# Output stage: the squares of the LRU half are added over four pieces on VectorE before TensorE sums them

**Profiler page.** The page is one execution under the profiler, slowest core; times in us unless marked ns, Lnnn a source line. Parts: engine busy times, 40 slices in busy tenths (PEclk is TensorE's granted clock), DMA queues, the critical chain, the costliest instruction groups (busy, mean ns, idle before and its releaser), DMA issues. The chain is left out here.

```text
span 2646.2 us, 39071 instructions
## 1 busy us (share of the span) xinstructions
PE 2238.5 (85%) x11360; PEld 1774.4 (67%) x11361; DVE 1568.9 (59%) x2072; ACT 1160.9 (44%) x1606; POOL 1100.0 (42%) x923
## 2 busy tenths in 40 slices
PE   7499768999879998985699967999999999999920
PEld 2278646666658777874588856778877877777710
DVE  1331136666468777787444456765657587577649
ACT  2522246654134444343111115655556565566524
POOL 1522211111066666666332213644444464554545
PEclk9799989999979999987899978999999999999965
DMA  7877714345767878635344426786578697688648
GB/s 276 336 239 244 256 54 153 142 156 226 285 197 255 293 255 272 220 130 223 108 143 144 149 84 249 293 315 212 204 277 293 226 343 261 246 310 296 251 174 350
DMA packets 316061, 604.63 MB, mean 228 GB/s; under 512 B 19632, under 2 KB 142632, under 8 KB 310444
## 3 DMA queue, kind: packets, MB, share of 16 engines
q1 hardware_dynamic: 279132, 457.46, 49.0%
q0 software_dynamic: 27600, 112.21, 11.5%
q10 hardware_dynamic: 9216, 33.56, 3.1%
HBM read 456.36 MB, written 146.80 MB: 228 GB/s over the span
## 5 line engine op out<-in xcount | busy, mean ns | idle before, releaser
L2328 DVE TENSOR_TENSOR e_w_lo<-e_raw,e_w_hi 128x2048 fp32r<-128x2048 f32 x129 | 363.3, 2857 | 88.6 <-ACT e_w_hi L2263 88.5
L2263 ACT ACTIVATE e_w_hi<-e_raw 128x2048 fp32r<-128x2048 f32 x192 | 357.9, 1909 | 131.1 <-issue 70.2
L2228 POOL TENSOR_TENSOR e_w_lo<-e_raw,e_w_hi 128x2048 fp32r<-128x2048 f32 x63 | 316.2, 5042 | 162.6 <-ACT e_w_hi L2263 153.5
L1711 PE MATMUL fill_ps<-h_slice,fill_w 128*128 128x512 f32 x864 | 231.4, 416 | 0.0
L1283 POOL TENSOR_TENSOR keys<-keys,blocks 128x256 f32<-128x256 f32 x160 | 140.1, 896 | 146.2 <-PE h_bank L1648 127.1
L1711 PEld LDWEIGHTS fill_ps<-h_slice,fill_w 128*128 128x128 f32 x864 | 163.6, 197 | 43.1 <-issue 1.8
L2426 PE MATMUL e_gate_ps<-e_w_hi,e_x_hi 128*128 128x512 f32 x384 | 162.5, 423 | 15.7 <-issue 11.9
L2214 POOL COPY e_idx<-e_slots 128x1 int32 (+1 forms) x49 | 38.8, 792 | 300.3 <-DMA e_xrow<-xh,e_idx 300.3
L1648 PE MATMUL h_bank<-queries,keys 64*128 64x128 f32 x1536 | 119.2, 297 | 49.7 <-DVE score L1540 26.8
L2426 PE MATMUL e_gate_ps<-e_w_hi,e_x_lo 128*128 128x512 f32 x384 | 155.4, 405 | 0.0
L2426 PE MATMUL e_gate_ps<-e_w_lo,e_x_hi 128*128 128x512 f32 x384 | 154.7, 403 | 0.0
(11 more groups left out here) (388 smaller groups left out, 4969.6 us busy)
## 6 DMA issues: line engine op xcount, KB each, us to landing
e_raw<-in_expert_w_gate SPq DMA_DIRECT2D x128, 512.0 KB, 7.1
e_raw<-in_expert_w_up SPq DMA_DIRECT2D x128, 512.0 KB, 8.4
e_raw<-in_expert_w_down SPq DMA_DIRECT2D x64, 1024.0 KB, 7.0
h_slice<-hh SPq DMA_DIRECT2D x80, 512.0 KB, 5.6
fill_w<-w SPq DMA_DIRECT2D x36, 1024.0 KB, 6.3
ybuf<-e_y ACTq DMA_DIRECT2D x48, 512.0 KB, 6.8
hh<-h_st SPq DMA_DIRECT2D x32, 512.0 KB, 3.0
ybuf<-zeros SPq DMA_DIRECT2D x32, 512.0 KB, 5.4
```

Source lines behind the costliest of these rows:

```text
L1711: mm = pe.matmul(fill_ps[u % 2][:], f_w[u % 3][:, k, a, :], hs[:, k, b, :], start=(k == 0 and term == 0), stop=(k == KD - 1 and term == 2))
L2228: pool.tensor_tensor(w_lo[p][:], raw[p][:], w_hi[p][:].bitcast(F32), ALU.subtract).then_inc(lo_done[p], 1)
L2263: nc.scalar.activation(w_hi[p][:], raw[p][:], ACT.Copy).then_inc(hi_done[p], 1)
L2328: dve.tensor_tensor(w_lo[p][:], raw[p][:], w_hi[p][:].bitcast(F32), ALU.subtract).then_inc(lo_done[p], 1)
```

**Starting point.**

| | before |
|---|---|
| median of 3 runs | 2649.35 us (2649.12 to 2650.71) |
| the profiled execution's own time | 2647.94 us |
| its span | 2646.2 us |
| PE busy | 2238.5 us, 85% |
| DVE busy | 1568.9 us, 59% |
| ACT busy | 1160.9 us, 44% |
| POOL busy | 1100.0 us, 42% |
| mean granted TensorE clock | 0.912 |

**Reference program.**

```python
def rms_norm(x, w):
    xf = x.astype(jnp.float32)
    y = xf * lax.rsqrt(jnp.mean(xf * xf, axis=-1, keepdims=True) + NORM_EPS)
    return (y * w.astype(jnp.float32)).astype(x.dtype)
...
    lru = rms_norm(lru * jax.nn.gelu(y_lru.astype(f32)), norm_lru_w)
...
    merged = jnp.concatenate([lru, hg.reshape(bsz, seq, D_HGRN)], axis=-1).astype(h.dtype)
    return merged @ w_out
```

**Modification.** GpSimd's squares (`sq`, 128x512) are no longer read by TensorE. VectorE adds the four pieces of a tile into one (`sq_k`, 128x128) with a reduction that reads the pieces as the innermost axis, and TensorE sums that with one product of one column. The reduction for tile n + 1 stands in VectorE's queue between the scale-and-add of lru_ps and the addition of hg_ps of tile n; that of tile 0 stands ahead of the loop. GpSimd waits for the reduction, where it waited for the sum, before it writes a buffer of squares again.

```diff
+        sq_k = [sb(f"lru_sq_k{i}", [P, P]) for i in range(2)]
+        sq_added = sem("sq_added")
...
-                pool.wait_ge(sum_mm, pos(n - 1))
+                pool.wait_ge(sq_added, pos(n - 1))
                 pool.tensor_tensor(sq[r][:], m[r][:, 0:CT, :], m[r][:, 0:CT, :], ALU.mult).then_inc(sq_done, 1)
...
+            def add_squares(v, r):
+
+                dve.wait_ge(sq_done, v + 1)
+                dve.wait_ge(sum_mm, pos(v - 1))
+                dve.tensor_reduce(sq_k[r][:], sq[r][:].rearrange("p k n -> p n k"), AX, ALU.add).then_inc(sq_added, 1)
+
+            add_squares(0, 0)
...
                 dve.scalar_tensor_tensor(out=x2[r][:], in0=lru_ps[:], scalar=st[r][:, 1:2], in1=xr[r][:],
                                          op0=ALU.mult, op1=ALU.add).then_inc(acc, 1)
+                if not (isinstance(n, int) and n == TOK_TILES - 1):
+                    add_squares(n + 1, 1 - r)
                 dve.wait_ge(y_mm, n + 1)
                 dve.wait_ge(acc, n + 1)
                 dve.tensor_tensor(x2[r][:], x2[r][:], hg_ps[:], ALU.add).then_inc(x2_done, 1)
...
-                pe.wait_ge(sq_done, n + 1)
+                pe.wait_ge(sq_added, n + 1)
                 pe.wait_ge(lru_rms, n)
-                for k in range(CT):
-                    mm = pe.matmul(sum_ps[:, 0:1], sq[r][:, k, :], g["ones"][:, 0:1], start=(k == 0), stop=(k == CT - 1))
-                mm.then_inc(sum_mm, 1)
+                pe.matmul(sum_ps[:, 0:1], sq_k[r][:], g["ones"][:, 0:1], start=True, stop=True).then_inc(sum_mm, 1)
```

**Forecast.** The prediction took TensorE to bound the output stage, about 1296 to 1545 us. Its sum was 2649.4 - 10.9 (passes removed) - 4 (clock drops), with the reduction hidden: about 2634 us, range 2620 to 2642.

**Effect.** Run time went down by 1.1%.

| | before | after |
|---|---|---|
| median of 3 runs | 2649.35 us (2649.12 to 2650.71) | 2619.65 us (2614.91 to 2623.43) |
| the profiled execution's own time | 2647.94 us | 2623.43 us |
| its span | 2646.2 us | 2621.7 us |
| PE busy | 2238.5 us | 2216.0 us |
| DVE busy | 1568.9 us | 1584.0 us |

The ratio of the times is 0.9885, with a 95% interval of 0.9859 to 0.9912: the changed kernel is 29.7 us, or 1.1%, faster by the medians. The profiled execution of the changed kernel was the slowest of its three, so the two traces lie 24.5 us apart, and only these 24.5 us can be read from rows.

A forecast was written before the change was run, and what follows sets the result against it.

The forecast's parts named there:

- TensorE bounds the stage, so passes taken out are time gained: Output stage: six of eight PE passes removed per tile, 0.114 us each, 0.68 us a tile, 10.9 us over 16 tiles.
- The reduction on VectorE is hidden: Output stage: 0.68 us reduction per tile fits into DVE's 4.93 us idle before hg_ps ends, ready 6 us early.
- The clock term: Output stage: some clock drops, about 1.6 us each, vanish behind shorter narrow products; estimated 4 us, some 15 if all.
- The narrow stretch: Output stage: narrow products ahead of the clock drop were said to shorten from 3.2 to 2.5 us.
- The rival for a slower end: Output stage: reduction waits for late loaded tiles, DVE holds PE up, ending about 2662 us; chance of slower 0.03.

**Why the prediction was wrong.**

The forecast was 2634 us, with a range of 2620 to 2642; measured were 2619.65 us, 14.35 us below the forecast and 0.35 us below the range. The direction was right, and each term came with the sign that was forecast, but one term, the clock's, was far too small.

**TensorE bounds the stage, so passes taken out are time gained: held.** Six of the eight short passes by which TensorE summed one tile's squares were removed. The forecast gave 0.68 us a tile from a pass of 0.114 us. Tiles at full clock went from 15.01 to 14.35 us, 0.66 us, or 9.9 us over the 15 distances between tiles (forecast: 10.9 over 16 tiles). At the start of the stage the six passes gained nothing, as the first wide product started 4.65 us behind the first squares before and 4.64 us after, and 1.5 us were given back, because the 51 instructions behind it ran at a mean clock of 0.78 instead of 0.89. The forecast had no such term.

**The reduction on VectorE is hidden: held, with a wrong size.** It was taken to last 0.68 us, like another reduction in the kernel that also reads 128x512. That one reads its pieces in place and gives 8 results a partition; the new one reads them with a stride and gives 128. It lasts 1.04 to 1.11 us (median 1.08) and ends 4.1 us before TensorE needs it, where 6 were expected. VectorE waited 4.93 us for the HGRN product before, and 2.19 us behind the reduction after, so the error cost nothing.

**The clock term: this step failed, by its size.** The prediction said that "some drops" of the clock would vanish with the shorter narrow stretch, "an estimated 4 us over the stage", and named 15 us if all went. In the trace all went, and they were worth 16.0 us. In the kernel before, 10 of 14 tiles lost 1.60 us each to a granted clock that fell from 1.00 to 0.50 behind the router's and the sum's short products (16.61 against 15.01 us); in the kernel after, all 14 tiles take 14.35 us at a granted clock of 1.00. These 16.0 us are the larger part of the gain: **the main cause of the measured outcome is that TensorE keeps its full clock from the first addition of the HGRN product to the last, 16.0 us, ahead of the removed passes themselves, 9.9 us.** The price of one drop had been read rightly (1.6 us); how many would go was the error. With 16 in place of 4 the forecast's own sum gives 2649.4 - 10.9 - 16 = 2622.5 us.

The 4 us rested on no row. It was set between none and all, though the trace of the kernel before already showed that four tiles kept their clock with the very same instructions. The narrow stretch was also put at 3.2 us, to become 2.5; by the trace it runs from 1421.10, where the router's product starts, to 1424.15, where the first wide product does, 3.05 us, and 2.38 us after the change. The shortening is the same, and nothing in the sum hangs on it.

The corrected sum of 2622.5 us lies inside the range, close to the 2623.43 us of the traced execution. The range reached only 2.5 us below that sum, while the three times of the changed kernel lie 8.5 us apart. So the clock term accounts for most of the distance to the forecast, and the last step out of the range came with the 5.2 us by which the median gain exceeds the traced one, which no row explains.

That the drops vanished is shown, for the one traced execution. That they vanished because the stretch of short products became shorter (from 2.85 to 2.18 us behind the addition of the HGRN product) is argued and not shown, as the distance between tiles changed with it and no run separates the two. In the kernel before, the fall began 0.2, 0.6 and 1.0 us behind the first wide product in three tiles in a row, and the fourth had none, so the moment at which a tile is met has a part in it. The Trainium skill ("TensorE: Matmul & The Clock Gate", section "What's actually happening") says that a monitor sets the clock gate by how busy the engine has been lately. This trace agrees in so far as every drop lies behind the short products. But the profile calls the engine busy for all of the 2.85 us of short products (2.85 us busy), and the clock fell to a mean of 0.61 in the 4.35 us behind them all the same, a mixture of its two levels of 1.2 and 2.4 GHz (0.50 and 1.00 in the profile). The profile's busy time thus doesn't tell whether a drop will follow.

**Size of the rest.** The two traced executions lie 24.5 us apart and the medians 29.7. The traced one of the changed kernel took 2623.43 us, the other two 2619.65 and 2614.91 us; where those two gained over the traced one isn't known. The three times of the kernel before lie within 1.6 us. In the traces, the stages ahead of the output stage took 3.3 us more after the change and those behind it 3.3 us less, with no change in their code.

**The rival for a slower end did not come about.** It was that VectorE would wait for late loads ahead of the addition that frees the bank of the HGRN product, at a price of 2662 us in all. (Its words, 1.5 us a tile more than the 0.7 us gained, would give 2673 us over 16 tiles; 2662 belongs to 1.5 us less the 0.7.) VectorE waited for the squares 3 times in the steady part of the stage, 4.6 us in all, and not once did TensorE wait there.

**What to carry to other kernels.**

Where TensorE is the bound, read the stage tile by tile and put the granted clock beside each distance. If tiles with equal instructions come in two lengths, the difference (here 1.60 us) times the number of long ones (here 10) is a second prize, which here was larger than the work removed. The long ones here had their drop behind a stretch of narrow products. In this case all drops went at once, so a small mean between none and all described neither end: give each end a chance of its own, and let the range cover both together with the spread between executions. And before work is moved to another engine, look at that engine's wait for the bounding engine in the same tile: 4.93 us of it hid a reduction of 1.08 us, although that was 1.6 times as long as assumed.

**What the runs showed that was not expected.**

The clock fell in a stage in which TensorE's busy time was the whole of every tile: short products count as busy in the profile, and yet the clock dropped behind them, in 10 of 14 tiles.

The new reduction costs more than others with the same size of input. This is its line in the kernel after:

```profile
L1904 DVE TENSOR_REDUCE lru_sq_k<-lru_sq x16: 1043/1083/1107, 1299.1 to 1511.8; 128x128 f32<-128x512 f32 x16
```

The three durations are the least, the median and the greatest in ns. The kernel before has four lines that reduce 128x512 f32, not one:

```profile
L1548 DVE TENSOR_REDUCE o_ss<-o_sq x16: 671/686/689, 790.1 to 1281.3; 128x8 f32<-128x512 f32 x16
L982 DVE TENSOR_REDUCE lru_o<-lru_o x4: 686/686/687, 693.6 to 718.6; 128x4 f32<-128x512 f32 x4
L2054 DVE TENSOR_REDUCE dest_f<-picked x2: 686/686/686, 1572.9 to 1574.6; 128x16 f32<-128x512 f32 x2
L2044 DVE TENSOR_REDUCE nwin<-over x1: 685/685/685, 1568.6 to 1568.6; 128x32 f32<-128x512 f32 x1
```

All four read their pieces in place, and with 4, 8, 16 or 32 results a partition they take the same 685 or 686 ns. The new one reads pieces 128 elements apart and writes 128 results a partition, and takes 1083. Work on GpSimd at the same time isn't the reason, as one of the new reductions took 1.07 us while GpSimd did nothing:

```profile
1312.52:1313.59 1.07, 1.07 (x6) 0.91 (x5) 1.07 (x2) 0.00 (x0) 0.00 (x0) 1.00 0.00 0
```

That makes the stride the likelier cause, but no run has the stride without the 128 results, so it isn't shown. The Trainium skill ("VectorE: DVE Perf Modes", section "The perf-mode tier table (the rule you actually need)") says that this operation only has its basic speed. No run here tries it otherwise, and the durations show that its price still isn't the same for the same input.
